# Where the squares of the mixer's input rows are added: on TensorE and VectorE, or on GpSimd

### What is the reference?

```python
def rms_norm(x, g):
    x32 = x.astype(jnp.float32)
    y = x32 * lax.rsqrt(jnp.mean(x32 * x32, axis=-1, keepdims=True) + EPS)
    return (y * g.astype(jnp.float32)).astype(x.dtype)

def swiglu_half(x, pre_g, w_gate, w_up, w_down, post_g):
    h = rms_norm(x, pre_g)
    u = jax.nn.silu(h @ w_gate) * (h @ w_up)
    return x + 0.5 * rms_norm(u @ w_down, post_g)

def run_layer(x, pos, token_mix, ff1, mix, ff2):
    x = swiglu_half(x, *ff1)
    mix_pre_g, w_in, b_igate, b_fgate, q_a_g, w_uq, kv_a_g, m_head_g, w_out, mix_post_g = mix
    mo, proj = mixer_projections(rms_norm(x, mix_pre_g), pos, w_in, b_igate, b_fgate, q_a_g, w_uq, kv_a_g)
    h_m, attn, new_state = token_mix(proj)
    ...
    x = x + rms_norm(merged @ w_out, mix_post_g)
    x = swiglu_half(x, *ff2)
    return x, new_state
```

### Which lines change?

GpSimd adds the squares of rows 1 to 6 to that of row 0, one after another. TensorE sums two sources, row 7 and GpSimd's total, both behind the products of row 7; before, it summed six, between the products. VectorE's two pair additions are gone. The squares of rows 1 to 7 go around four buffers, and ScalarE waits for GpSimd's additions before it fills one again. GpSimd issues the transfers for the mixer after its additions.

```diff
@@ -406,7 +406,7 @@
 
         fpre = names("fpre", "sq", "added", "sum", "root", "inv", "spread", "hf", "th", "hi", "lo")
         fpost = names("fpost", "sq", "acc", "sum", "root", "inv", "spread", "x")
-        pre = names("pre", "hi", "lo", "sq", "pair", "summed", "sum", "root")
+        pre = names("pre", "hi", "lo", "sq", "pair", "sum", "root")
         ff = names("ff", "w_hi", "w_lo", "used", "s_done", "snap", "silu", "ut", "u_hi", "u_lo", "tu", "ev11", "ev22", "ev21",
                    "ev12", "yp")
         ff["raw"] = [sem(f"ff_raw{s}") for s in range(2)]
@@ -451,7 +451,13 @@
                 nc.tensor.matmul(PS[:, bank, 0:tiles * P], ONES[:], FILL[:, 0:tiles].rearrange("p a n -> p (a n)"),
                                  start=True, stop=True)
 
-        SQ = [PAIR[:, 0], PAIR[:, 1], TF[:, 0], TF[:, 1], ACC[:]]
+        SQ_SUM = PAIR[:, 0]
+        SQ_PARTS = [PAIR[:, 1], TF[:, 0], TF[:, 1], ACC[:]]
+        ADDED = KD - 2
+
+        def sq_tile(k):
+
+            return SQ_PARTS[(k - 1) % len(SQ_PARTS)] if k else SQ_SUM
 
         BANKS = ((0, 1, 2), (3, 4, 5))
         BANK_OF = (0, 2, 0, 1, 0, 2, 0)
@@ -1233,9 +1239,9 @@
                 act.wait_ge(p["x"], k + 1)
                 g = GROW["mix_pre_g"] + k
                 nc.scalar.activation(H_HI[:, k], X[:, k], ACT.Copy, scale=GCOLS[:, g:g + 1]).then_inc(pre["hi"], 1)
-                if k >= len(SQ):
-                    act.wait_ge(pre["summed"], (k - len(SQ)) // 2 + 1)
-                nc.scalar.activation(SQ[k % len(SQ)], X[:, k], ACT.Square).then_inc(pre["sq"], 1)
+                if k > len(SQ_PARTS):
+                    act.wait_ge(pre["pair"], k - len(SQ_PARTS))
+                nc.scalar.activation(sq_tile(k), X[:, k], ACT.Square).then_inc(pre["sq"], 1)
             split_hi(act, 4)
             act.wait_ge(pre["sum"], 1)
             frame_roots(PRE_SUM, D).then_inc(pre["root"], 1)
@@ -1260,9 +1266,6 @@
                 nc.vector.scalar_tensor_tensor(out=X[:, k], in0=X[:, k], scalar=GCOLS[:, g:g + 1], in1=spread_at(POST_SPREAD),
                                                op0=ALU.mult, op1=ALU.mult).then_inc(dve_step, 1)
                 steps["dve"] += 1
-                if k in (3, 5):
-                    dve.wait_ge(pre["sq"], k - 1)
-                    nc.vector.tensor_tensor(SQ[k - 3], SQ[k - 3], SQ[k - 2], ALU.add).then_inc(pre["pair"], 1)
                 if 0 < k < KD - 1:
                     low(k - 1)
                 dve.wait_ge(dve_step, steps["dve"])
@@ -1288,6 +1291,11 @@
             keep_busy(7, 5)
 
         def fpost_pool(pool, p):
+            for k in range(1, ADDED + 1):
+                pool.wait_ge(pre["sq"], k + 1)
+                if k > 1:
+                    pool.wait_ge(pre["pair"], k - 1)
+                nc.gpsimd.tensor_tensor(SQ_SUM, SQ_SUM, sq_tile(k), ALU.add).then_inc(pre["pair"], 1)
             pool.wait_ge(p["x"], KD)
             for dst, name in ((CACHE_KR[:], "cache_rope_rows"), (CACHE[:], "cache_rows"), (KEEP[:], "keep"), (JUNK[:], "junk")):
                 pool.dma_start(dst, a[name]).then_inc(slots_in, 16)
@@ -1378,13 +1386,10 @@
                     if k == ks[-1]:
                         last.then_inc(w_used, 1)
 
-                    if k in (1, 3):
-                        pe.wait_ge(pre["pair"], (k + 1) // 2)
-                        frame_sums(SQ[k - 1], PRE_SUM, k == 1, False).then_inc(pre["summed"], 1)
-                    elif k >= 4:
-                        pe.wait_ge(pre["sq"], k + 1)
-                        done = pre["sum"] if k == KD - 1 else pre["summed"]
-                        frame_sums(SQ[k % len(SQ)], PRE_SUM, False, k == KD - 1).then_inc(done, 1)
+            pe.wait_ge(pre["sq"], KD)
+            frame_sums(sq_tile(KD - 1), PRE_SUM, True, False)
+            pe.wait_ge(pre["pair"], ADDED)
+            frame_sums(SQ_SUM, PRE_SUM, False, True).then_inc(pre["sum"], 1)
 
 
             def keys(h):
```

### Where does the old version spend its time?

How to read it: one execution, slowest core, us unless ns; L and a number is a source line. 1 busy time by engine, 2 the same in 40 slices (tenths; PEclk the granted TensorE clock), 3 DMA queues, 4 the chain that set the end, 5 groups by cost and what they waited for, 6 DMA issues and landing times.

```text
span 615.3 us, 10965 instructions; the slowest of 8 cores (612.5 to 615.3 us)
## 1 busy us (share of the span) xinstructions
PE 596.4 (97%) x4155; PEld 531.0 (86%) x4155; DVE 517.9 (84%) x738; ACT 378.9 (62%) x679; POOL 19.4 (3%) x40
## 2 busy tenths in 40 slices
PE   5899999999999999999999999999999899999996
PEld 4899999999999999999998998987789766666663
DVE  2799999889999999799999979678826667999994
ACT  3467666666756555567565655568633637887874
POOL 4000000000000000000000000300002000000000
PEclk8999999999999999999999999999999989999999
DMA  8422422444342325242426621737604575999990
GB/s 227 127 77 79 129 98 66 132 118 114 94 131 76 120 87 137 74 135 69 138 70 205 191 60 70 219 109 242 217 28 152 215 238 185 305 339 347 352 317 20
DMA packets 68666, 94.00 MB, mean 153 GB/s; under 512 B 2680, under 2 KB 59059, under 8 KB 63752
## 3 DMA queue, kind: packets, MB, share of 16 engines
q1 hardware_dynamic: 67168, 90.37, 47.0%
q0 software_dynamic: 1264, 2.88, 1.5%
q10 hardware_dynamic: 184, 0.06, 0.1%
HBM read 92.65 MB, written 0.65 MB: 152 GB/s over the span
## 4 chain that ended last, share of the span: by engine, by line
PE 89%; DVE 6%; ACT 2%; DMA 2%; issue 1%; SPq 0%; DVEq 0%; ACTq 0%
PE PS L560 49%; PE PS L1690 10%; PE PS L1652 7%; PE PS L1467 4%; PE PS L1398 4%; PE PS L606 3%; PE PS L1331 3%; DMA X<-in_x_cols 2%; PE PS L428 2%; PE PS L1591 2%; PE PS L1346 1%; PE PS L1547 1%; PE PS L1581 1%; PE PS L1571 1%; PE PS L1494 1%
## 5 line engine op out<-in xcount | busy, mean ns | idle before, releaser
L560 PE MATMUL PS<-HHI,WQ_LO 128*128 128x256 f32 x560 | 158.6, 283 | 0.0
L560 PE MATMUL PS<-HHI,WQ_HI 128*128 128x256 f32 x560 | 158.6, 283 | 0.0
L560 PE MATMUL PS<-HLO,WQ_HI 128*128 128x256 f32 x560 | 158.6, 283 | 0.0
L662 ACT ACTIVATE WQ_HI<-SB 128x512 fp32r<-128x512 f32 (+1 forms) x128 | 78.4, 614 | 52.9 <-DVE SB L711 30.4
L560 PEld LDWEIGHTS PS<-HHI,WQ_HI 128*128 128x128 f32 x560 | 107.6, 192 | 0.0
L560 PEld LDWEIGHTS PS<-HHI,WQ_LO 128*128 128x128 f32 x560 | 107.6, 192 | 0.0
L560 PEld LDWEIGHTS PS<-HLO,WQ_HI 128*128 128x128 f32 x560 | 107.6, 192 | 0.0
L1203 DVE TENSOR_TENSOR W_LO<-RING,W_HI 128x1024 fp32r<-128x1024 f32 x74 | 87.9, 1219 | 10.0 <-ACT W_HI L1198 9.5
L560 PE MATMUL PS<-UHI,WQ_HI 128*128 128x256 f32 x308 | 87.8, 285 | 1.1 <-DVE ULO L784 0.5
L560 PE MATMUL PS<-ULO,WQ_HI 128*128 128x256 f32 x308 | 87.2, 283 | 0.0
L560 PE MATMUL PS<-UHI,WQ_LO 128*128 128x256 f32 x308 | 87.2, 283 | 0.0
(11 more groups left out here) (372 smaller groups left out, 1172.6 us busy)
## 6 DMA issues: line engine op xcount, KB each, us to landing
RING<-in_w_gu SPq DMA_DIRECT2D x22, 1024.0 KB, 8.5
RAWP<-in_w_ff_gate SPq DMA_DIRECT2D x22, 512.0 KB, 3.9
RAWP<-in_w_ff_up SPq DMA_DIRECT2D x22, 512.0 KB, 5.2
RING<-in_w_dn SPq DMA_DIRECT2D x11, 1024.0 KB, 12.6
RAWP<-in_w_ff_down SPq DMA_DIRECT2D x8, 1024.0 KB, 5.1
RING<-in_w_out SPq DMA_DIRECT2D x4, 1024.0 KB, 5.9
RAWP<-in_w_ff_down SPq DMA_DIRECT2D x4, 768.0 KB, 4.3
X<-in_x_cols SPq DMA_DIRECT2D x4, 512.0 KB, 8.0
```

The lines of the kernel that those rows point to most:

```text
L560: last = nc.tensor.matmul(PS[:, bank, 0:HT], w, h, start=i in (P1, P7, P2) and k == 0 and s == 0, stop=k == n - 1 and s == 2, skip_group_c ...
L662: nc.scalar.activation(wide(WQ_HI[:, i], n), src, ACT.Copy).then_inc(f["w_hi"], 1)
```

### How fast was the old version?

| | |
|---|---|
| median of three runs | 618.08 us |
| the profiled execution | 617.98 us, span 615.3 us |
| spans of the cores | 612.5 to 615.3 us |
| PE (TensorE matmul) busy | 596.4 us, 97% |
| DVE (VectorE) busy | 517.9 us, 84% |
| ACT (ScalarE) busy | 378.9 us, 62% |
| POOL (GpSimd) busy | 19.4 us, 3% |
| mean granted TensorE clock of the cores | 0.989 to 0.994 |

### What did the forecast say?

VectorE paces the rows until 378.80 us, then TensorE alone; with 0.8 us off VectorE, TensorE becomes bound by the last LO parts. Keys 1.1 to 1.5 us earlier, 0.9 us counted at the end: 617.2 us, 615.7 to 618.8 (8 in 10).

### What happened to the run time?

Slower: a run takes 0.85% more time than it did.

The kernel with the change takes 623.39 us (median of four runs) beside 618.01 us for the kernel before: a ratio of 1.0085, 95% interval 1.0069 to 1.0101, so 4.3 to 6.2 us slower. The interval lies clear of 1.

What follows compares the result with a forecast made beforehand.

Steps and rivals of the forecast that it cites:

- The step that failed: Rows before the keys: VectorE needs over 2 us a row, so each GpSimd addition is done before the next square comes.
- the strongest way to slower: GpSimd's additions stop VectorE while they run, 6 x 0.91 = 5.5 us; about 621.4 us; slower by over 2%: 0.02.
- GpSimd's addition was put at 0.91 us: Adding squares on GpSimd: a quarter of its 3.65 us product of 2048 elements, 0.91 us each.
- five rows of products: TensorE from 378.80 us to the keys: products of 1.66 to 1.87 us a row, each followed by a sum.
- VectorE's gain from the two pair additions: VectorE's rows: two additions of 0.69 us taken out, counted at 0.4 us each, 0.8 in all.
- The keys were to come 1.1 to 1.5 us earlier: TensorE bound by the last LO parts, then two rows and two sums: keys at 390.3 to 390.7.
- The forecast: Whole kernel: most of the keys' gain reaches the end, a part may be lost; 0.9 us counted, 617.2 us.

### Why was the prediction wrong?

**The main cause.** GpSimd's additions stop VectorE, which paces this stage. GpSimd's addition of two SBUF tiles (128x512, 1.32 us) and VectorE's operations with two SBUF inputs hardly run at the same time: whichever began first is let through. Each of GpSimd's first five additions starts 0.1 us ahead of VectorE's addition of the old X, which grows from 0.69 to 1.77 us and ends 0.5 us behind GpSimd's; the sixth starts behind VectorE, and it is GpSimd's that grows, to 1.84 us. Six such additions put beside the otherwise unchanged kernel, their result unused, make it 0.80% slower (624.00 us); the changed kernel without them is 0.24% faster than the kernel before, where with them it is 0.85% slower.

The Trainium skill, "SBUF — State Buffer", section "SBUF: two separate sides", states this: VectorE and GpSimd share a pair of SBUF ports under an exclusive lock, held for the whole instruction, and a VectorE operation with two SBUF inputs contends for it, but only with a GpSimd operation that reads SBUF. The traces agree on both halves: 1.77 us beside an addition, 0.68 us beside a memset of 1.27 us. No VectorE operation that reads PSUM ran beside one of the additions.

**The sum, from the first scaling of X to the keys, on the slowest core.** The rest of the change gives 1.17 us back (21.86 us against 23.03, with GpSimd's additions taken out). The held-up VectorE costs 27.37 - 21.86 = 5.51 us, which is 5 x 1.08 us and 0.1; 27.37 us is the changed kernel with TensorE's waits filled by idle products, so that its clock stays at 1.00, and five cores of the changed kernel itself, whose clock did not fall, have 27.34 to 27.36. The fallen clock costs 28.82 - 27.37 = 1.45 us. Together the keys come 5.79 us later; by the medians the end comes 5.4 us later.

**The step that failed** is the one that held each of GpSimd's additions to be done before the next square comes, and so put their cost at nothing. It compared GpSimd's time with the time it has, and was right in that: from the second addition on GpSimd waits 1.90 us for each square. It left out of its sum what VectorE does meanwhile. The stopping of VectorE stood in the prediction only as the strongest way to slower, at 621.4 us, and outside the range that was given. It is what happened. The 5.5 us which that way counted for the stop (six additions of 0.91 us) are the 5.51 us measured by luck alone: five additions were held up, by 1.08 us each.

The trace of the kernel before showed such a stop at another place, and the prediction did not use it. GpSimd multiplies two SBUF tiles there while VectorE works (start, us, engine, line, operation):

```profile
469.85 3.65 POOL L2262 TENSOR_TENSOR KW<-KTT,DECAY 128x2048 f32<-128x2048 f32 x1 [16.53 <-DVE KTT L2113]
```

```profile
470.90 0.69 DVE L2093 TENSOR_REDUCE NMAX<-PS 128x1 f32<-128x512 f32 x1 [0.59 <-PE PS L1548]
...
471.69 2.08 DVE L2099 TENSOR_SCALAR PROB<-PROB,TOTAL 128x512 f32<-128x512 f32 x1
...
475.02 0.49 DVE L2099 TENSOR_SCALAR PROB<-PROB,TOTAL 128x512 f32<-128x512 f32 x1
```

VectorE's scaling of PROB, a tile in SBUF times a column of factors, takes 2.08 us beside GpSimd's multiplication and ends 0.27 us behind it; the next one takes 0.49 us. It is so on all eight cores. The reduction, which reads PSUM, takes 0.69 us beside it and 0.68 us elsewhere. So an operation with one full SBUF tile was held up too. No run took this multiplication out, so that it is the cause is read from the trace and not tested.

**Mis-sized.** GpSimd's addition was put at 0.91 us, a quarter of a multiplication of four times the size (3.65 us). It took 1.32 us, 1.9 times VectorE's 0.69; why a quarter of the size takes more than a quarter of the time was not measured. One of the five rows of products that were read as 1.66 to 1.87 us took 1.64, which moves nothing.

**Not seen at all: the clock.** On the slowest core, with four sums fewer and VectorE late, TensorE worked 1.86 of 4.00 us between the rows, and its granted clock fell from 1.00 to 0.50 just as row 7 came: the last two rows of products took 5.02 us, where they take 3.50 at a clock of 1.00. Three cores of eight had this; on the other five TensorE worked as little (1.97 of 4.00 us on one of them) and the clock stayed at 1.00, so that the little work alone does not explain the fall. With idle products in those waits TensorE worked 3.90 of 4.00 us, and the clock stayed at 1.00 on all eight cores. The kernel without GpSimd's additions kept 1.00 on all eight without any fill.

**What was right.** VectorE's gain from the two pair additions that it is spared was put at 0.8 us. Without GpSimd's additions the last LO part ends 17.35 us behind the first scaling (371.44 to 388.79), where it was 18.11 us (368.76 to 386.87): 0.76 us. The keys were to come 1.1 to 1.5 us earlier, and without GpSimd's additions they come 1.17 us earlier. This gain reaches the end: that kernel takes 0.9976 of the time of the kernel before. The forecast, 0.9 us less than before, was thus that of the kernel without GpSimd's additions (0.6 to 2.4 us less).

### What carries over to other kernels?

Before moving work to GpSimd, look at what VectorE does in the same microseconds and not only at whether GpSimd has time: additions that read SBUF there cost VectorE 1.08 us each, five times on the path, to save it two additions of 0.69 us. In a profile this does not show as a wait but as one line whose duration grows (0.69 to 1.77 us) while its shape stays; compare the minimum with the median of a line. And when an engine ahead of TensorE gets slower, look at TensorE's granted clock behind the gap, since it can add a second loss: 1.45 us here, on three cores of eight, and on none with idle products in the gap.

### What did the runs show that was not expected?

GpSimd's start follows ScalarE's square, and so does VectorE's next addition, so the two met in every row: five additions of X out of eight were held up, by the same 1.08 us. The sixth collision fell on the LO parts (2.44 us for two in place of 1.63) and cost almost nothing, because TensorE was on row 6's products meanwhile (the last two rows took 3.57 us in place of 3.50 at a clock of 1.00). A memset as long as an addition, begun at the same place, left VectorE's time unchanged.
